# Scores of an attention unit: another division over two PSUM banks, and one mask product for both edges of a band

### What is the reference?

```python
# per tile of 128 queries, per head; scale is folded into the gains
s_s = q @ k_selected.T          # chosen blocks of 64 rows, and causal
s_w = q @ k_window.T            # 0 <= t - key <= 512
m_w = (dist >= 0) & (dist <= WINDOW)
p   = softmax(where(mask, s, NEG))
out = g0 * o_compressed + g1 * (p_s @ v_s) + g2 * (p_w @ v_w)
```

### Which lines change?

Scores of a unit with more than four blocks are divided as evenly as may be: five as 3+2, six as 3+3, seven as 4+3, eight as 4+4. The first run ends at the end of the first bank, so that the row of scores stays contiguous and begins 128 columns in where the first run has three blocks. In a window unit of five blocks the order of the blocks in the row becomes 1, 2, 3, 0, 4: the oldest and the newest, read from the keys with a step, fill the second run, and one product of 256 columns adds both masks. The products with the values take the blocks in the same order. The two masks lie side by side in one tile. Maximum and exponential start at the new offset.

```diff
+    @staticmethod
+    def parts(it):
+        nb = Plan.blocks(it)
+        if it[0] == "su" or it[1] < 4:
+            return [nb], 0
+        first = (nb + 1) // 2
+        return [first, nb - first], (4 - first) * P
+
+    @staticmethod
+    def block_order(it):
+        nb = Plan.blocks(it)
+        if it[0] == "u" and it[3] == 1 and it[1] >= 4:
+            return [*range(1, nb - 1), 0, nb - 1]
+        return list(range(nb))
...
-                for c in range(0, nb, 4):
-                    m = min(4, nb - c)
-                    a, w = j * stride + c * P, m * P
+                all_keys = st.ka[:, br, h // 4, :].rearrange("p (n t) -> p n t", t=P)
+                c = 0
+                for m in sizes:
+                    a, w = offset + j * stride + c * P, m * P
                     causal = c + m == nb
-                    low = br == 1 and i >= 4 and c == 0
-                    keys = st.ka[:, br, h // 4, (b0 + c) * P:(b0 + c) * P + w]
-                    pe.matmul(s[:, a:a + w], st.qa[:, i % 2, h, :], keys, start=True, stop=False)
-                    ins = pe.matmul(s[:, a:a + w], st.qb[:, i % 2, h, :], keys, start=False,
-                                    stop=not (masked or causal or low))
+                    edges = causal and br == 1 and i >= 4
+                    if not edges:
+                        first = b0 + plan.block_order(it)[c]
+                        keys = all_keys[:, first:first + m, :]
+                    else:
+                        keys = all_keys[:, b0:b0 + nb:nb - 1, :]
+                    out = s[:, a:a + w].rearrange("p (n t) -> p n t", t=P)
+                    pe.matmul(out, st.qa[:, i % 2, h, :], keys, start=True, stop=False)
+                    ins = pe.matmul(out, st.qb[:, i % 2, h, :], keys, start=False, stop=not (masked or causal))
...
-                    if low:
-                        ins = pe.matmul(s[:, a:a + P], st.identb[:, :], st.low[:, :], start=False, stop=not causal)
-                    if causal:
-                        ins = pe.matmul(s[:, a + w - P:a + w], st.identb[:, :], st.causal[:, :], start=False,
+                    if edges:
+                        ins = pe.matmul(out, st.identb[:, :], st.edge[:, :, :], start=False, stop=True)
+                    elif causal:
+                        ins = pe.matmul(s[:, a + w - P:a + w], st.identb[:, :], st.edge[:, 1, :], start=False,
                                         stop=True)
+                    c += m
...
-                                    st.vhl[:, br, plan.first_block(it) + b, g, :], pt, start=False,
+                                    st.vhl[:, br, plan.first_block(it) + plan.block_order(it)[b], g, :], pt, start=False,
...
-                    ins = act.activation(st.p[:, un % 3, a:a + w], s[:, a:a + w], ACT.Exp,
+                    ins = act.activation(st.p[:, un % 3, a:a + w], s[:, offset + a:offset + a + w], ACT.Exp,
...
+                if nh == 1:
+                    scores = s[:, offset:offset + w].unsqueeze(1)
+                else:
+                    scores = s[:, 0:nh * stride].rearrange("p (h k) -> p h k", h=nh)[:, :, 0:w]
```

More of the change, by code:

```diff
@@ L1062, in scores @@
             n_heads, stride = heads_at_once(i)
+            sizes, offset = plan.parts(it)
             for j in range(n_heads):
                 h = it[2] + j
-                for c in range(0, nb, 4):
-                    m = min(4, nb - c)
-                    a, w = j * stride + c * P, m * P
+                all_keys = st.ka[:, br, h // 4, :].rearrange("p (n t) -> p n t", t=P)
+                c = 0
+                for m in sizes:
+                    a, w = offset + j * stride + c * P, m * P
                     causal = c + m == nb
-                    low = br == 1 and i >= 4 and c == 0
-                    keys = st.ka[:, br, h // 4, (b0 + c) * P:(b0 + c) * P + w]
-                    pe.matmul(s[:, a:a + w], st.qa[:, i % 2, h, :], keys, start=True, stop=False)
-                    ins = pe.matmul(s[:, a:a + w], st.qb[:, i % 2, h, :], keys, start=False,
-                                    stop=not (masked or causal or low))
+                    edges = causal and br == 1 and i >= 4
[7 more added lines that the diff above has]
+                    ins = pe.matmul(out, st.qb[:, i % 2, h, :], keys, start=False, stop=not (masked or causal))
                     if masked:
@@ L1285, in act_attention @@
                 w, stride = Plan.width(it)
+                offset = plan.parts(it)[1]
                 for j in range(plan.n_heads(it)):
                     a = j * stride
-                    ins = act.activation(st.p[:, un % 3, a:a + w], s[:, a:a + w], ACT.Exp,
+                    ins = act.activation(st.p[:, un % 3, a:a + w], s[:, offset + a:offset + a + w], ACT.Exp,
                                          bias=st.nmax[:, un % 4, j:j + 1], accum_out=st.sums[:, un % 4, j:j + 1])
@@ L1566, in dve_attention @@
                 w, stride = Plan.width(it)
-                dve.tensor_reduce(st.nmax[:, un % 4, 0:nh],
-                                  s[:, 0:nh * stride].rearrange("p (h k) -> p h k", h=nh)[:, :, 0:w], AX.X, ALU.max,
-                                  negate=True).then_inc(st.max_ready, 1)
+                offset = plan.parts(it)[1]
+                if nh == 1:
+                    scores = s[:, offset:offset + w].unsqueeze(1)
+                else:
+                    scores = s[:, 0:nh * stride].rearrange("p (h k) -> p h k", h=nh)[:, :, 0:w]
+                dve.tensor_reduce(st.nmax[:, un % 4, 0:nh], scores, AX.X, ALU.max, negate=True).then_inc(
+                    st.max_ready, 1)
         if plan.unit_at(n - 2):
@@ L1797, in build @@
         st.pool_p, st.pool_s = own("pool_p", [P, 28 + P]), own("pool_s", [P, 60 + P])
-        st.identb, st.causal = own("identb", [P, P], BF16), own("causal", [P, P], BF16)
-        st.low, st.onehot = own("low", [P, P], BF16), own("onehot", [P, 16], BF16)
+        st.identb, st.edge = own("identb", [P, P], BF16), own("edge", [P, 2, P], BF16)
+        st.onehot = own("onehot", [P, 16], BF16)
         st.cadd_p, st.ok_p = own("cadd_p", [P, 8, 32]), own("ok_p", [P, 8, 32])
@@ L1947, in _ @@
             dve.wait_ge(st.consts, consts_done)
-            dve.tensor_copy(st.causal[:], st.const_in[:, 0, :]).then_inc(st.zeroed, 1)
-            dve.tensor_copy(st.low[:], st.const_in[:, 1, :]).then_inc(st.zeroed, 1)
+            dve.tensor_copy(st.edge[:, 1, :], st.const_in[:, 0, :]).then_inc(st.zeroed, 1)
+            dve.tensor_copy(st.edge[:, 0, :], st.const_in[:, 1, :]).then_inc(st.zeroed, 1)
             dve.tensor_copy(st.onehot[0:16, :], st.onehot_in[:]).then_inc(st.zeroed, 1)
```

### What does the profiler show before the change?

The page is one execution under the profiler, slowest core; times in us unless marked ns, Lnnn a source line. Parts: engine busy times, 40 slices in busy tenths (PEclk is TensorE's granted clock), DMA queues, the critical chain, the costliest instruction groups (busy, mean ns, idle before and its releaser), DMA issues.

```text
span 3217.0 us, 47164 instructions
## 1 busy us (share of the span) xinstructions
PE 3019.4 (94%) x19259; PEld 2863.1 (89%) x19259; DVE 1361.2 (42%) x1996; ACT 881.7 (27%) x1636; POOL 474.3 (15%) x428
## 2 busy tenths in 40 slices
PE   7999999999999999979788888889899999999999
PEld 6999989999999998979676677776798999999999
DVE  6233242332323341557456677762725233333232
ACT  3001131111111121332345555551613111111111
POOL 3122310000000040000243333331231000000000
PEclk9999999999999999989779899996999999999999
DMA  3111111111111113310100000003031111111112
GB/s 115 47 46 39 46 33 46 45 43 43 46 39 46 40 40 106 124 42 30 52 1 1 1 1 1 1 23 86 14 108 34 45 46 46 39 46 39 46 45 75
DMA packets 52573, 142.01 MB, mean 44 GB/s; under 512 B 8602, under 2 KB 23834, under 8 KB 50970
## 3 DMA queue, kind: packets, MB, share of 16 engines
q1 hardware_dynamic: 52442, 140.22, 13.8%
HBM read 125.53 MB, written 18.73 MB: 45 GB/s over the span
## 4 chain that ended last, share of the span: by engine, by line
PE 81%; DVE 9%; ACT 5%; issue 2%; POOL 2%; DMA 1%; ACTq 0%; SPq 0%; DVEq 0%; POOLq 0%
PE acc L114 60%; PE acc L541 7%; PE acc L1106 3%; PE aux L1166 3%; DVE nmax L1567 2%; ACT p L1288 2%; DVE pt_l L1231 1%; PE aux L1179 1%; PE acc L1071 1%; ACT pt_h L1238 1%; PE acc L1072 1%; POOL p L1356 1%; DVE hlo L175 1%; POOL sqacc L212 1%; DVE hidlo L441 1%
## 5 line engine op out<-in xcount | busy, mean ns | idle before, releaser
L114 PE MATMUL acc<-hhi,whi 128*128 128x364 f32 x2496 | 555.4, 331 | 37.9 <-DVE hlo L175 19.6
L114 PE MATMUL acc<-hlo,whi 128*128 128x364 f32 x2496 | 554.5, 330 | 0.0
L114 PE MATMUL acc<-hhi,wlo 128*128 128x364 f32 x2496 | 554.1, 331 | 0.0
L114 PEld LDWEIGHTS acc<-hhi,whi 128*128 128x128 f32 x2496 | 436.0, 189 | 43.1 <-issue 18.6
L96 ACT ACTIVATE whi<-raw 128x1024 fp32r<-128x1024 f32 x168 | 177.2, 1055 | 1006.4 <-PE acc L114 996.8
L114 PEld LDWEIGHTS acc<-hhi,wlo 128*128 128x128 f32 x2496 | 436.9, 189 | 0.0
L114 PEld LDWEIGHTS acc<-hlo,whi 128*128 128x128 f32 x2496 | 436.0, 190 | 0.0
L449 DVE TENSOR_TENSOR x<-acc,x 128x1092 f32<-128x1092 f32 x128 | 165.9, 1296 | 477.3 <-PE acc L114 477.3
L114 PE MATMUL acc<-hidhi,whi 128*128 128x364 f32 x1536 | 343.6, 332 | 6.5 <-DVE hidlo L441 6.5
L114 PE MATMUL acc<-hidlo,whi 128*128 128x364 f32 x1536 | 340.1, 330 | 0.0
L114 PE MATMUL acc<-hidhi,wlo 128*128 128x364 f32 x1536 | 338.9, 328 | 0.0
(11 more groups left out here) (205 smaller groups left out, 4124.1 us busy)
## 6 DMA issues: line engine op xcount, KB each, us to landing
raw<-in_w_units_dram SPq DMA_DIRECT2D x168, 512.0 KB, 3.6
rraw<-in_w_rows_dram SPq DMA_DIRECT2D x10, 1024.0 KB, 4.9
x<-in_xT_dram SPq DMA_DIRECT2D x8, 546.0 KB, 7.8
x_spill<-x SPq DMA_DIRECT2D x1, 4368.0 KB, 16.8
x<-x_spill SPq DMA_DIRECT2D x8, 546.0 KB, 4.7
out_yT_dram<-x SPq DMA_DIRECT2D x8, 546.0 KB
cc<-in_cmp_pool_dram SPq DMA_DIRECT2D x16, 256.0 KB, 2.8
out_s_win_dram<-in_cache_win_dram SPq DMA_DIRECT2D x1, 3968.0 KB
```

The source lines that it names most:

```text
L114: ins = pe.matmul(st.acc[:, 3 * m_set + n, 0:PIECE], w[:, slot, c:c + P], h[:, k, n * PIECE:(n + 1) * PIECE], start=(k == 0 and n_pass == ...
```

### What were the times without the change?

| | before |
|---|---|
| median of three runs | 3222.24 us (3216.3 to 3225.84) |
| profiled execution, its own time | 3219.07 us |
| its span | 3217.0 us |
| TensorE matmuls busy | 3019.4 us (94%) |
| VectorE busy | 1361.2 us (42%) |
| ScalarE busy | 881.7 us (27%) |
| GpSimd busy | 474.3 us (15%) |
| scores L1071 on the chain that ended last | 1% of the span |
| scores L1072 on it | 1% |
| transposes L1106, products L1166 on it | 3% each |

### Faster or slower?

Change in run time: -0.22%.

| | before | after |
|---|---|---|
| median | 3222.75 us (9 runs, 3216.3 to 3225.84) | 3215.22 us (9 runs, 3209.7 to 3219.69) |
| profiled execution, its own time | 3219.07 us | 3219.69 us |
| its span | 3217.0 us | 3217.8 us |
| TensorE matmuls busy | 3019.4 us | 3010.2 us |

The ratio of the runs is 0.9978 with a 95% interval of 0.9968 to 0.9987: 7 us faster, between 4 and 10.

A forecast was written before the change was run, and what follows sets the result against it. The prediction took TensorE to bound most, but not all, of a pair of heads in attention: 64 x 0.12 + 16 x 0.1 = 9.3 us less work, about half arriving, so 3222 - 5 = 3217 us, between 3210 and 3224 in 8 of 10 cases.

The forecast's parts named there:

- the direct gain that was forecast: Attention stretch: TensorE's work falls by 9.3 us, of which about half arrives, 5 us, up to 9 if later waits shrink.
- That the 384-wide product costs 0.175 us: Window unit's score products: 384 columns estimated halfway between 0.12 and 0.23 us; the unit goes from 0.84 to 0.72 us.
- The selected units of tile 4: Tile 4's 16 selected units: twice 0.055 us saved on products, bias products' widths evening out, 0.1 us each.
- What in the change saves it: Five-block window unit: 384- plus 256-wide products replace 512- plus 128-wide; one 0.13 us mask product replaces two of 0.07.
- That TensorE bounds most of a pair of heads: Attention: TensorE busy 255 of 295 us; first unit's scores on the chain, second's saving becomes waiting; about half arrives, 5 us.
- The way to the slower side: 80 units: stepped key reads or a bank-crossing maximum cost 0.15 us more each, giving 3229 us; slower by over 0.3%: 0.07.

The follow-up runs named there:

- a second comparison: The whole change run again, unedited, against the kernel before on the same chip: 3213.32 us (10 runs), ratio 0.9973 (0.9962 to 0.9985).

### Why was the prediction right, and where its steps missed?

The prediction was 3217 us within 3210 to 3224, most likely inside 0.3%; measured were 3215.2 us, 7 us less than before, and 9.8 us less in the means of a second comparison. The range and the direction hold, but that the time lies so near is luck in part: only half of the direct gain that was forecast came, and a gain through the clock that was not forecast made up for it. The main cause of the outcome is that a window unit's scores take 0.72 us of TensorE in place of 0.84, which works in two ways: directly, for the few units that have their scores on the chain, and, for the larger part, through the granted clock, which rose from 0.960 to 0.9635 with the change. That the clock rises with the change is measured; by what path the shorter units raise it stays open.

**That the 384-wide product costs 0.175 us: right.** The trace has 0.18 and 0.17. The window unit went from 0.84 to 0.72 us, as summed. The selected units of tile 4 were forecast to save 0.1 us each; the gaps between maxima that they shorten did so by 0.05. TensorE's work then fell by about 8.5 us (an estimate: 64 times 0.12 and 16 times 0.05) where 9.3 had been forecast. That its busy time fell by 9.2 us in the first pair of traces is chance, as in the second pair it fell by 26.5 us, with the half clock in it.

**What in the change saves it: right in sum, wrong in its parts.** The prediction gave 0.11 us to the division and 0.01 to the mask product. With the division alone the unit took 0.78 us: each brings 0.06. The difference lies in the first product behind a short mask product. Its step was 0.14 at 128 columns and 0.20 at 256, against 0.12 for a 256-wide product behind another. In the trace of before its weight load starts together with the mask product (both at 2003.92 us), while elsewhere the load starts one product ahead. That this late load is why the step is long was not tested by itself. Either way the division alone loses half of its gain there, and taking the mask from between the runs gives it back. When the fifth block's two products were made 256 columns wide in the old kernel, the first cost 0.06 us more and the other 0.01 or less. The Trainium skill, "TensorE: Matmul & The Clock Gate", section "Back-to-back issue gap", says that in a stream of loads and products the spacing is set by both together; the traces agree in kind, with 0.12 us for 128 and for 256 columns of this fp32r stream.

**That TensorE bounds most of a pair of heads, so that about half of the saving arrives, 5 us: too much, by a factor of two.** It should have been counted: of the 16 window units of a tile only four or five shorten the gap between two maxima of VectorE, by 0.11 to 0.14 us each. Summed over all window units that no half clock touches it is 2.3 us in both traces of the change, and 0.2 us more from tile 4's selected units where 0.8 had been expected (half of 16 times 0.1). The place on the chain is mostly the second of a pair, not the first as the prediction took it: with the even division alone, and two masks, 1.06 us came in both places together, 0.33 with only the first unit of each pair divided, and 0.91 with only the second.

**What the prediction left out: the granted clock.** It held the clock fixed, and that was worth more than the direct gain. From the first unit of tile 4 to the first unit of the samples the change gained 6.3 us in each of its two traces over the first trace of the kernel before; 4.1 of them are what that kernel loses in four stretches of half clock of 3.4 us, near 1960 (0.7 us), 2056 (1.0), 2145 and 2158 us (2.4 together), and the other 2.2 are the direct steps. The stretches come again in its second trace and in neither trace of the change. Over whole runs the mean clock was 0.9635 against 0.9603 on the same chip, at 1.8 us for each 0.001, while the kernel before run against itself kept 0.9599 and a ratio of 1.0003. With the even division alone (0.78 us a unit) it was 0.9619 against 0.9602, half of the rise for half of the saving. The four stretches make 0.0021 of the mean clock (13.6 us at half of it in 3217); where the rest of the rise lies isn't shown. Nor does less work remove such stretches everywhere: with only one unit of each pair divided, each trace has one of 10.2 us near 2060 to 2066 us, and the one near 2056 us, worth 1.0, is also gone when the fifth block's products are made wider, which adds work. Why the shorter units keep the clock up isn't shown: TensorE's wait just ahead of such a stretch is no longer in the kernel before (1.15 us, ending at 2144.51) than at the same place with the change (1.33 us, ending at 2140.61). The Trainium skill, "TensorE: Matmul & The Clock Gate", section "A second HAM failure mode: psum-queue depth-cycling", tells of a kernel whose short idle moments between groups of products made the clock swing between its two levels. The stretches here, amid waits of a microsecond or so, look alike, but no run here tests it.

**What is given back.** At the first attention unit of the samples, which comes between the units of tile 7, the change was some 6 us ahead of the kernel before. From there to the next window unit it loses 1.8 us (1.4 in the second trace). TensorE comes 6.4 us earlier to the samples' keys, and their load is issued 6.4 us earlier too, but takes 4.7 us to land where it took 3.8 (4.5 against 3.7 in the second traces). TensorE in time, before (in brackets the idle time and what ended it):

```profile
2190.80 0.66 PE L1089 MATMUL acc<-ktc,q 64*32 64x256 f32 x8 [0.72 <-DMA ktc<-in_win_kt_dram]
```

And after:

```profile
2185.39 1.03 PE L1113 MATMUL acc<-ktc,q 64*32 64x256 f32 x8 [1.63 <-DMA ktc<-in_win_kt_dram]
```

The wait for the key load grows from 0.72 to 1.63 us (1.41 in the second trace of the change). The rest of the 1.8 us is that half clock sets in one unit sooner, ahead of these products (1.03 us in place of 0.66). Behind the wait TensorE works at half clock in every kernel, for 44 to 68 us at a stretch: 58 and 65 before, 68 and 48 after. From there to the last attention unit the change fell back by 2.2 us in one trace and gained 5.9 in the other, by that length; no trace ties it to a kernel. Behind the last unit, where the two kernels do the same work, the first trace of the change loses 3.1 us more: 17 us at half clock between 2325 and 2460 us, against 7 before. These losses together are why the first pair of traces showed equal spans.

**The way to the slower side didn't come.** Keys read with a step cost nothing: the 256-wide products over the oldest and the newest block step on after 0.12 us like others. The maximum over 640 columns took 814 ns on average both with the bank's end behind 512 and behind 384 of them, the exponential 797 and 798 ns (1835 to 2130 us).

### What carries over to other kernels?

When a short product behind a small mask product looks wasteful, price mask and product as a pair: here the first wider product behind the mask cost 0.06 us, half of the division's gain, until the mask moved out from between the runs. Count the units whose work really ends a wait, by the gaps between successive instructions of one fixed kind, before a saving on a busy engine is multiplied by the number of units. And where TensorE shows short stretches of half clock around a change, put its cost per 0.001 of mean clock beside the direct gain: here it was the larger term, and single traces of one kernel differed by as much (the kernel before had 249 and 263 us at half clock in its two traces, the change 249 and 214).

### What did the runs show of the hardware that was not expected?

- An fp32r product of 128 columns steps in 0.12 us, like one of 256, but only behind another fp32r product. Behind a 128-wide bf16 mask product the steps were 0.14 and 0.20 to 0.21 us, in the 43 to 48 window units that full clock covers in each of three traces (before, the division alone, the wider fifth block).
- Gaps between like instructions mostly repeated to 0.01 us over eight traces where the clock was full, so that steps of 0.06 us could be read from single executions whose totals scatter by 10 us.
- The mean granted clock follows the kernel: 0.9635 against 0.9603 on one chip in the same session, with 0.12 us less of TensorE work in each of 64 units. Single traces do not follow it so: stretches of half clock also came and went with the execution (10.2 or 3.4 us near 1860 us in two traces of one kernel).
